# Two state copies moved from tile 0 to the last tile, and two background pieces of tile 0 shifted by one group

### What does this kernel compute?

```python
def _layer(x, c, conv_hist, pool_hist, pos0, ...):
    mod = (silu(c) @ w_ada + b_ada)[:, None, :]
    sh1, sc1, g1, sh2, sc2, g2 = split(mod, 6)
    h = rms(x) * (1 + sc1) + sh1
    a_val, a_gate, u, ga, gb = split(h @ w_in)            # five times 1024 columns
    a = a_val * sigmoid(a_gate)
    a_ext = concatenate([conv_hist, a])                   # 30 old rows first
    conv = depthwise_conv(a_ext, conv_w) + conv_b         # width 31
    o_a = silu(layer_norm(conv) * ln_g + ln_b) @ w_conv_out
    u_ext = concatenate([pool_hist, u])                   # 15 old rows first
    pooled = trailing_means(u_ext, (2, 4, 8, 16)) - u
    o_b = ((pooled @ pool_mix) * pool_scale) @ w_pool_out
    m = sigmoid(ga) * o_a + sigmoid(gb) * o_b
    x = x + g1 * (m @ w_out)
    h2 = rms(x) * (1 + sc2) + sh2
    x = x + g2 * (square(relu(h2 @ w_ff1)) @ w_ff2)
    return x, a_ext[:, -30:], u_ext[:, -15:]              # y, new conv state, new pool state
# both groups go through it; y = rms(x) * final_g
```

### Which lines change?

The two DMAs that copy old rows of `sconv` and `spool` from DRAM to DRAM are issued after stage A of the last tile (t = 3), and no longer between stages U and G 0 of tile 0. In G 1 of tile 0 the two steps of the sample layer norm run after groups 1 and 3 (before: 0 and 2), the first step of the prompt's layer norm after group 4 (before: 3), the four pieces of the first merge after groups 2 to 5 (before: 3 to 6), and those of the second merge after groups 6 and 7 and groups 0 and 1 of PO (before: 7, and 0 to 2 of PO).

```diff
@@ stage_A
             if last:
+                S.op("sp", lambda e: e.dma_start(out=ncs_old, in_=sconv[:, LS:HC, :]), dma_key=("o", 5), out_dma=True)
+                S.op("sp", lambda e: e.dma_start(out=nps_old, in_=spool[:, LS:HP, :]), dma_key=("o", 6), out_dma=True)
                 S.op("sp", lambda e: e.dma_start(out=ncpo, in_=a32[:, 0:NCH * HC]), reads=[a32B], dma_key=("o", 0), out_dma=True)
@@ tile 0
         mg0, mg1 = merge_po(0), merge_po(1)
-        S.op("sp", lambda e: e.dma_start(out=ncs_old, in_=sconv[:, LS:HC, :]), dma_key=("o", 5), out_dma=True)
-        S.op("sp", lambda e: e.dma_start(out=nps_old, in_=spool[:, LS:HP, :]), dma_key=("o", 6), out_dma=True)
         stage_G(0, 0, hooks((0, cv(6)), (3, md(SH2, 0)), (3, cv(7)), (7, md(SH2, 1))), chains)
-        stage_G(0, 1, hooks((0, step(lns)), (2, s_pool), (2, step(lns)), (3, step(lnp)), *[(j, step(mg0)) for j in (3, 4, 5, 6)],
-                            (6, step(lnp)), (7, step(lnp)), (7, step(mg1))))
+        stage_G(0, 1, hooks((1, step(lns)), (2, s_pool), (3, step(lns)), (4, step(lnp)), *[(j, step(mg0)) for j in (2, 3, 4, 5)],
+                            (6, step(lnp)), (7, step(lnp)), (6, step(mg1)), (7, step(mg1))))
         load_x(1)
         n1 = norm1(1)
-        stage_PO(0, hooks(*[(j, step(mg1)) for j in range(3)], *[(j, step(lnp)) for j in range(6)], *[(j, step(n1)) for j in (1, 3, 5, 7)]))
+        stage_PO(0, hooks(*[(j, step(mg1)) for j in range(2)], *[(j, step(lnp)) for j in range(6)], *[(j, step(n1)) for j in (1, 3, 5, 7)]))
```

### What does the profiler show before the change?

The page is one execution under the profiler, slowest core; times in us unless marked ns, Lnnn a source line. Parts: engine busy times, 40 slices in busy tenths (PEclk is TensorE's granted clock), DMA queues, the critical chain, the costliest instruction groups (busy, mean ns, idle before and its releaser), DMA issues.

```text
span 1243.8 us, 25421 instructions; the slowest of 8 cores (1236.5 to 1243.8 us)
## 1 busy us (share of the span) xinstructions
PE 1111.1 (89%) x6514; PEld 534.1 (43%) x6514; DVE 667.1 (54%) x1065; ACT 522.5 (42%) x984; POOL 464.3 (37%) x413
## 2 busy tenths in 40 slices
PE   1599993878999999986999999899999999979995
PEld 0354552434445555442444444444444444424442
DVE  1311221335587577652589787645897876440002
ACT  3136871423537502532546414435474135246500
POOL 5124735246311333836412245674113256420011
PEclk9999996899999999998999999999999999979998
DMA  9999597479879999695689578593676644423321
GB/s 179 198 175 165 80 178 119 107 180 197 173 141 162 180 162 203 157 233 184 141 190 209 134 179 236 200 271 104 171 202 178 180 154 172 170 102 136 137 101 68
DMA packets 40687, 205.52 MB, mean 165 GB/s; under 512 B 4016, under 2 KB 4400, under 8 KB 26544
## 3 DMA queue, kind: packets, MB, share of 16 engines
q0 software_dynamic: 20160, 76.62, 40.1%
q1 hardware_dynamic: 20384, 127.28, 30.0%
HBM read 237.58 MB, written 45.34 MB: 227 GB/s over the span
## 4 chain that ended last, share of the span: by engine, by line
PE 78%; DMA 9%; DVE 4%; issue 4%; POOL 3%; ACT 2%; POOLq 0%; DVEq 0%; SPq 0%; ACTq 0%
PE ps L395 50%; PE ps L1129 18%; PE ps L728 6%; DMA ring<-wblk 5%; DMA xT<-xin 3%; POOL accN L459 2%; PE ps L492 2%; DVE tn L661 1%; PE ps L486 1%; DVE xT L687 1%; DMA yo<-xT 1%; POOL dgp L716 1%; ACT tq L469 1%; POOL tn L826 1%; PE ps L733 1%
## 5 line engine op out<-in xcount | busy, mean ns | idle before, releaser
L788 DVE SCALAR_TENSOR_TENSOR ps<-aext,cw_sb,ps 128x512 f32<-128x512 bf16 x552 | 368.7, 750 | 4.9 <-PE ps L728 4.9
L395 PE MATMUL ps<-h,ring 128*128 128x512 bf16 x1280 | 296.6, 387 | 30.3 <-DMA ring<-wblk 12.5
L395 PE MATMUL ps<-s_t,ring 128*128 128x512 bf16 x1280 | 292.2, 384 | 14.3 <-ACT s_t L828 9.8
L1129 PE MATMUL ps<-r2f,ring 128*128 128x512 bf16 x1024 | 223.3, 379 | 0.0
L459 POOL TENSOR_TENSOR accN<-accN,tq 128x512 f32<-128x512 f32 x84 | 106.6, 1269 | 277.9 <-ACT tq L469 272.5
L395 PEld LDWEIGHTS ps<-h,ring 128*128 128x128 bf16 x1280 | 124.0, 100 | 184.6 <-issue 51.7
L395 PEld LDWEIGHTS ps<-s_t,ring 128*128 128x128 bf16 x1280 | 123.8, 99 | 164.3 <-issue 26.3
L335 POOL DMA_DIRECT2D ring<-wblk x72 | 52.9, 735 | 279.9 <-PE ps L395 185.5
L1129 PEld LDWEIGHTS ps<-r2f,ring 128*128 128x128 bf16 x1024 | 99.7, 98 | 118.9
L469 ACT ACTIVATE tq<-xT 128x512 f32<-128x512 f32 x84 | 50.9, 624 | 212.6 <-DVE xT L1133 184.8
L395 PE MATMUL ps<-pooled,ring 128*128 128x512 bf16 x512 | 115.9, 383 | 7.6 <-ACT ring L1009 5.6
(11 more groups left out here) (132 smaller groups left out, 986.6 us busy)
## 6 DMA issues: line engine op xcount, KB each, us to landing
ring<-wblk POOLq DMA_DIRECT2D x72, 1024.0 KB, 13.8
ring<-wscr SPq DMA_DIRECT2D x68, 1024.0 KB, 6.5
wscr<-ring SPq DMA_DIRECT2D x32, 1024.0 KB, 10.6
xT<-xin SPq DMA_DIRECT2D x8, 1024.0 KB, 10.7
yo<-xT SPq DMA_DIRECT2D x12, 512.0 KB, 5.8
yo<-xT SPq DMA_DIRECT2D x8, 256.0 KB, 2.2
ncs_old<-sconv SPq DMA_DIRECT2D x1, 1664.0 KB, 21.6
xT<-shist POOLq DMA_DIRECT2D x4, 272.0 KB, 32.2
```

What stands on the lines that cost most here:

```text
L395: S.op("pe", lambda e, l=l, r=r, i=i: e.matmul(ps[:, c0:c1], lhsT=l, rhs=r, start=(i == 0), stop=(i == n - 1)), reads=lB + rB, writes=[pB])
L788: S.op("dve", lambda e, j=j, k=k, ps=ps: e.scalar_tensor_tensor(out=ps[:, 0:NT], in0=aext[:, j, k:k + NT], scalar=cw[:, j, k:k + 1], in1=p ...
L1129: S.op("pe", lambda e, k=k, pw=pw, slot=slot: e.matmul(pw[:, 0:NT], lhsT=slot[:, k * 128:(k + 1) * 128], rhs=r2f[:, k * 512:(k + 1) * 512] ...
```

### What were the times without the change?

| | us |
|---|---|
| three runs | 1245.39, 1250.95, 1406.76 |
| median | 1250.95 |
| the profiled execution, its own time | 1245.34 |
| its span on the slowest core, core 3 | 1243.8 |
| spans of all cores | 1236.5 to 1243.8 |
| TensorE matmul busy | 1111.1 (89%) |
| VectorE, ScalarE, GpSimd busy | 667.1, 522.5, 464.3 |

### What did the forecast say?

TensorE bounds most of the kernel, but float32 weight blocks and full DMA engines hold tile 0's second half. Gains of 5 + 9 + 3 us less 1 us take 16 us off 1,247: 1,231 us predicted, range 1,220 to 1,246.

### What happened to the run time?

The edit saved 1.2% of the run time.

| | before | after |
|---|---|---|
| median of 4 runs, us | 1248.21 | 1232.28 |
| lowest, us | 1245.39 | 1230.63 |
| ratio, with its 95% interval | | 0.9882 (0.9844 to 0.9919) |
| profiled execution, its own time, us | 1245.34 | 1231.99 |
| spans of the eight cores, us | 1236.5 to 1243.8 | 1217.1 to 1230.5 |

The change takes 1.2% off. Runs in which some of the cores ran at a lower clock are left out of every ratio and every mean here, but not of the medians; the means are 1247.3 us before and 1232.5 us after, 14.8 us apart.

The account below looks back on a forecast made before the run.

Parts of the forecast that it names:

- Main cause: Tile 0: GpSimd's 23.86 us without a releaser is the wait for the first gate block's scratch write, behind SyncE's copies.
- the wait of 12.04 us for VectorE: Tile 0: TensorE waits for a VectorE op behind GpSimd's late pooling chain; 9 of 12.04 us counted as gain.
- The step on transfer time: Tile 0, DMA engines full: taking out 2.4 MB at 195 GB/s frees up to 12 us of transfer.
- The 6.75 us wait for a block: Tile 0: TensorE waits for a float32 weight block; 5 of 6.75 us counted as gain.
- The step on the shifted pieces: Tile 0: later layer norm puts a gate group ahead of the VectorE wait; moved merge puts its last piece before ScalarE's squares.
- 4.62 us wait for a merged piece: TensorE waits for a merged piece behind ScalarE's squares of the x tile; 3 of 4.62 us counted as gain.
- a gate group's 2 us ahead of the VectorE wait: Tile 0: sample layer norm one group later puts a gate group, about 2 us, ahead of TensorE's VectorE wait.
- The last tile: TensorE is busy 40.00 of 40 us, DMA share 0.68, five blocks ahead; the moved copies are charged 1 us.
- The route to a slower kernel: Copies land ahead of the last tile's weight blocks and drain the ring; tile 0 stays bound by blocks: about 1,258 us.
- The likeliest case: Whole kernel: 17 us gained in tile 0 less 1 us in the last tile, 16 us off 1,247.
- the first two waits: Tile 0: TensorE's 6.75 us wait on a block and 12.04 us on a VectorE op, counted for 5 and 9 us.

### Why was the prediction right, and where its terms were not?

The prediction was 1,231 us, the measured time 1,232.28. The cause that it named is the right one, but its terms were off in both directions. Where marks are compared, the mark is GpSimd's block load just ahead of tile 0's output projection, the median of the cores in one profile (297.8 us before, 283.2 after).

**Main cause: right.** The prediction read the 23.86 us in which GpSimd stood still as the wait for the scratch write of the first gate block, held up by the copies. That was so. The two state copies stood on SyncE's queue right ahead of the write that saves the first gate block to scratch. GpSimd's next weight load overwrites the ring slot that this write reads, so it waited; GpSimd's pooling work stood behind that load, a VectorE op behind the pooling, and TensorE behind VectorE. With nothing but the order of write and copies turned round, and the copies still in tile 0, the kernel took 1229.55 us against 1244.70, a ratio of 0.9879 (0.9863 to 0.9896): all of the change's gain. The write landed after 17.2 us and not 32.1, GpSimd issued its next load at 180.76 and not at 197.25 us, and the wait of 12.04 us for VectorE was gone. With the copies moved to the last tile and nothing else changed, the kernel took 1231.25 us against the same 1244.70.

The Trainium skill, in DMA: Bandwidth & Descriptors, section "Queues, rings and completion order", says that the chip's DMA engines take turns between queues, and take the descriptors of one queue in ring order. This case's traces agree: at the same traffic, the 1 MB write took 32.1 us behind the copies of its own queue and 17.2 us ahead of them, while the load that GpSimd issued on another queue at 160.5 us took 35.9 and 35.2 us. The page gives no time for either, and the traces don't show the descriptors.

**The step on transfer time failed.** The prediction said that 2.4 MB less traffic frees up to 12 us in a stretch where the DMA engines are full. Traffic as such was worth little: moving the copies to the last tile was not measurably better than reordering them (1231.25 and 1229.55 us), and in tile 0 only 2.5 us lies between their marks (279.8 and 282.3). With the copies kept in tile 0, TensorE still waited 7.95 us for a weight block, and the time was no worse. The 6.75 us wait for a block, which the prediction counted on for 5 us, did not have to go for the gain to appear; the late GpSimd queue had to. Where that wait goes, a wait for VectorE's late op (5.43 us) takes its place: on core 3 TensorE went on at 194.93 us in the change and at 195.88 with only the order turned round. So the two waits ought not to have been priced one by one.

**The step on the shifted pieces failed in its sign.** The prediction counted 3 of the 4.62 us wait for a merged piece, and a gate group's 2 us ahead of the VectorE wait. With the pieces shifted and the copies left in place the kernel was slower, 1250.59 against 1244.70 us, ratio 1.0045 (1.0029 to 1.0061). The gate group brought nothing: the wait behind it was 13.19 us where it had been 12.04, and ended at nearly the same time (212.08 and 212.72 us), because the next group needs the same late result. The layer norm's sum, which had stood there before, had needed it too.

The merge wait did shrink, to 0.64 us, but the 4.62 us had been that of core 3 alone: before, the longest wait of this kind was 1.65 to 4.62 us on the eight cores, in the middle 2.7. And what stands behind it grew. The waits of stage CO for the layer norm's last pieces sum to 2.3 to 4.0 us on the eight cores before, and to 6.5 us on each after (1.80 and 5.20 us are the longest of them on core 3). The layer norm's pieces are made by VectorE, GpSimd and ScalarE in turn and were not sooner done: from the copy of their broadcast row on ScalarE to the start of the last piece it took 35.9 us with the copies moved alone, and 36.2 us in the change. TensorE came sooner and waited there instead. Sooner merge pieces also made a new wait of 2.99 us, on every core, for a copy of a merged piece on ScalarE. In the timeline of the change on core 3, ScalarE has

```profile
230.03 0.81 ACT L828 ACTIVATE s_t<-tn,vecs 128x512 bf16<-128x512 f32 x1 [2.58 <-POOL tn L826]
230.75 0.58 ACT L1011 ACTIVATE ring<-ps 128x512 bf16<-128x512 f32 x1
```

The copy from PSUM stands behind a layer norm piece for which ScalarE waited 2.58 us on GpSimd, and TensorE starts its next gate group only behind the copy, at 231.47 us. A kernel with the merge shift but without the layer norm shift shows the same two waits (2.99 and 5.19 us), so the merge shift makes them. Whether it accounts for the whole 0.45% was not timed.

**The last tile: 1 us charged, none found.** Leaving the copies out altogether gave 1235.21 us, not less than the change, though these times can't resolve 1 us. A weight load beside the copies took 20.9 us to land where the one in the same window before took 8.3, and TensorE did the same 98.50 us of work from 840 to 940 us in both traces. The route to a slower kernel that the prediction named, a drained ring in the last tile, did not come: one block was late, and TensorE did not wait for it.

**The sum.** The likeliest case was 16 us off: 5 + 9 + 3 - 1. In tile 0 the copies alone gave 18.0 us (mark at 279.8 against 297.8), more than the 14 put on the first two waits, and with the shifted pieces the mark was 3.4 us later (283.2; 5.6 when run again), where the prediction had added 3. In the kernel's time the copies alone gave 13.6 us by the means, near the 13 that the prediction had for them with the 1 us for the last tile taken off, and the change 14.8 us in one comparison and 10.9 us in the other. So the cause and its rough size were right, and that the total agreed to 1.3 us is partly luck: an error on each side cancels, and the change run again had a median of 1237.65 us beside 1248.45 for the kernel before. Whether the shifted pieces cost anything once the copies are gone stays open in the time (ratio 0.9896 without them, 0.9882 and 0.9910 with them). What is shown is that they are not needed for the gain.

### What carries over to other kernels?

Before pricing a bulk copy by its bytes, look at what stands behind it on the same queue: a small transfer that frees a buffer can be worth more than all the copy's traffic, and putting it first may cost nothing. When an engine waits on a DMA issue, add up the work that this engine owes others behind the issue; the wait that TensorE shows may name a third engine. And before counting a removed wait as gain, look for the next wait on the same consumer and when it would have ended.

### What did the runs show of the hardware that was not expected?

GpSimd's issue came 4.66 to 4.77 us behind the landing of the scratch write that it waited for, on all eight cores of all eight traces, whether the write took 15 or 32 us: with the copies moved alone, for instance, core 3's landing is at 158.18 + 16.1 = 174.3 and the issue at 178.98, and with the write put first 158.83 + 17.2 = 176.0 and 180.76. What fills these 4.7 us isn't shown in the profile.

Copies on SyncE's queue slowed a 1 MB weight load on GpSimd's queue much more than the write that SyncE had issued just ahead of them. The load issued beside them took 32.3 to 35.5 us on the eight cores, against 17.5 to 20.4 with the copies moved away; the write took 15.0 to 17.5 us, against 15.6 to 16.6.
